# Projecting the first two tiles of a hybrid decoder step in one stage, with a first tile of 272 columns

## The chip, the cores and the metric

The kernel runs on all 8 cores of one Trainium2 chip. Every core runs the same program on its own share: one of the 8 prompt sequences and 16 of the 128 samples. No core waits for another. The metric is the device time of the slowest core, in microseconds (us); less is better.

## What is computed

A prompt sequence of 2048 tokens with 16 learned tokens ahead, 2064 in all, and 16 samples of 8 tokens (128 tokens), go through two decoder layers. Layer 0 mixes tokens by a gated delta rule, layer 1 by pooling over windows. Behind each mixer stands a gated feed-forward block with a short causal convolution. Cut to what matters:

```python
def gdn_mixer(h, conv_prev, S0, ...):                 # layer 0, D_MODEL = 1024
    proj = jnp.einsum('bld,de->ble', h, w_in)         # q, k, v, z: 4 x 1024 columns, and 16 logits
    qkv_c, conv_new = causal_dwconv(conv_prev, qkv, conv_w)      # width 4
    qkv_c = jax.nn.silu(qkv_c)
    q = l2norm(q) * (GDN_DK ** -0.5); k = l2norm(k)   # 8 heads of 128
    beta = jax.nn.sigmoid(b_logit); g = -jnp.exp(A_log) * jax.nn.softplus(a_logit + dt_bias)
    o, S = gated_delta_rule(q, k, v, g, beta, S0, chunk)
    o = o * lax.rsqrt(jnp.mean(o * o, axis=-1, keepdims=True) + EPS) * norm_w * jax.nn.silu(z)
    return jnp.einsum('ble,ed->bld', o, w_out), conv_new, S

def gated_delta_rule(...):                            # per chunk: T = (I + strict lower part)^-1
    v_new = U_c - W_c @ S
    o = qd_c @ S + A_c @ v_new
    S = S * gt_c + kd_c.T @ v_new                     # S goes from chunk to chunk

def conv_ffn(h, prev, w_up, conv_w, conv_b, w_down):  # D_FF = 2816
    u = jnp.einsum('bld,df->blf', h, w_up)
    a, b = (causal_dwconv(prev, u, conv_w)[0] + conv_b) split in two
    return jnp.einsum('blf,fd->bld', jax.nn.silu(a) * b, w_down)

x = x + gdn_mixer(rmsnorm(x));  x = x + conv_ffn(rmsnorm(x))     # layer 0
x = x + pool_mixer(rmsnorm(x)); x = x + conv_ffn(rmsnorm(x))     # layer 1
y = rmsnorm(x)
```

The states of the convolutions, of the pooling and of the delta rule go in for the samples and come out for both.

## The kernel before

**Tiles.** Activations stand with features on the partitions and tokens in columns. The tokens are cut into six tiles (`TILES`). Tile 0 has 400 columns in chunks of 16, 128, 128 and 128; tiles 1 to 4 have 384 in three chunks; tile 5, the last, has one prompt chunk of 128 and the 128 sample tokens. A weight is used for one tile at a time, so every tile loads all weights again.

**Stages.** A tile k goes through the projection P (16 pieces of weights, 32 items of 8 matmuls: 24 of q, k, v with convolution, 8 of z), the decay factors (`pe_decay` and its like, parts 0 to 3), the delta rule (`pe_chunk`, in steps named by `chunk_schedule`), the output projection O (64 matmuls of L1707), up 0 (352 of L1041), down 0 (176 of L1454), the mix of layer 1, up 1 and down 1. In the main loop of each engine stage A of tile k is O, up 0 and down 0 (called its first half here), B is the mix of tile k together with the projection of tile k + 2, and C is up 1 and down 1 (its layer-1 half). The delta rule of tile j is woven into C of tile j - 2 and A of tile j - 1, step by step, by `woven` and `parts`; that of tile 1 stands in A of tile 0 alone; that of the last tile, which has no C of its own beside other work, in C of tile 3 and A, B and C of tile 4. It has 190 steps for three chunks; for the last tile 162, 61 of them for its prompt chunk.

**The front.** Ahead of the loop each engine does, one after the other: load and norm of tile 0, projection 0, decay 0, the delta rule of tile 0 (`first_schedule`) with load and norm of tile 1 woven in, projection 1, decay 1. `first_schedule` runs chunks 1, 2 and 0 side by side up to the states of chunk 1 (149 steps), and then the inversion of chunk 3 with what is left of chunks 1 and 2 beside it, and the end of chunk 3.

**Weights.** A piece is 2048 columns of bf16 (1408 in down stages) in a ring `WS` of `NW` = 10 slots. The first time it comes from `wts` in f32 through GpSimd's queue, which converts (L806, `pool_weight`). A third of the pieces of O, U and D is written back to `w16` in tile 0, 1 and 2 each (L827 in `sp_weight`) and read as bf16 through SP's queue from then on (L840); until then it is read as f32. The projection's pieces are read as f32 in tile 0 and for nine pieces of tile 1; all 16 and the mixer's map are converted from DRAM to DRAM (L814, `pool_convert`) during tile 0's delta rule and read as bf16 then. A slot is loaded again when TensorE has used it (`piece_wait`) and its write-back, if any, has landed. Each engine works in its own order; waits are on semaphores (`Sig`).

**PSUM and the vector work.** The projection's items go through five banks (`R_P`). ScalarE does the last tap (L1089) and tap 2 (L1093) of an item, VectorE the others (L1152), GpSimd adds tap 2 (L1002), ScalarE applies Silu (L1074).

## Time and profile before

| | us |
|---|---|
| device time, median of 3 runs | 2128.51 (2109.41 to 2216.39) |
| the profiled execution's own time | 2110.72 |
| span of its slowest core (core 4) | 2108.9 |
| spans of the 8 cores | 2092.9 to 2108.9 |
| granted TensorE clock, mean of a core | 0.920 to 0.926 |
| TensorE busy (matmuls) | 1770.7 (84%) |
| VectorE busy | 1404.4 (67%) |
| ScalarE busy | 1168.6 (55%) |
| GpSimd busy | 933.2 (44%) |
| in the chain that ended last: TensorE, VectorE, ScalarE | 56%, 14%, 11% |

All rows are of core 4. Matmuls are pipelined, so a busy TensorE is not TensorE at its peak; DMA's share is that of 16 engines, and a little over 1 where all are full.

### The profile page before, as it was taken

To read this page: it belongs to the slowest core of one execution; us is meant where nothing else is said; L and a number is where in the kernel's file an instruction comes from. 1 tells how busy PE (TensorE), PEld (TensorE's weight loads), DVE (VectorE), ACT (ScalarE), POOL (GpSimd) and SP (SyncE) were. 2 spreads that over 40 slices of the span, in tenths; PEclk is the share of its full clock that TensorE was granted. 3 is DMA by queue.
4 is the path that set the end of the run, shared out by engine and by line. 5 is a ranking of instruction groups with operands and counts; after the bars stand their busy time and mean duration, and the time that the engine had idled before them with its cause. 6 is when DMAs were issued, how large, how long until landed. Compare 5 with 4: busy or idle time off the path is not lost.

```text
span 2108.9 us, 46766 instructions; the slowest of 8 cores (2092.9 to 2108.9 us)
## 1 busy us (share of the span) xinstructions
PE 1770.7 (84%) x14974; PEld 1141.0 (54%) x14974; DVE 1404.4 (67%) x2546; ACT 1168.6 (55%) x2479; POOL 933.2 (44%) x1134
## 2 busy tenths in 40 slices
PE   6775888887898798889989899989689886899877
PEld 2554545553565455456555456556556554457756
DVE  4535657658775677785776785785875684766575
ACT  4543646636753655863664774673674661535444
POOL 4722445427553356554345553244232244553352
PEclk9766889999999999999999999999799997999978
DMA  9983497664999877788958577777345547589844
GB/s 178 176 97 61 97 182 152 107 185 114 180 176 192 223 151 234 162 176 198 248 137 260 142 184 200 193 186 245 121 137 182 173 150 256 196 298 329 261 146 142
DMA packets 120491, 381.02 MB, mean 181 GB/s; under 512 B 12976, under 2 KB 26416, under 8 KB 119472
## 3 DMA queue, kind: packets, MB, share of 16 engines
q1 hardware_dynamic: 91632, 277.91, 39.6%
q0 software_dynamic: 28624, 100.14, 31.6%
q8 instruction: 129, 2.11, 0.4%
q14 instruction: 106, 0.87, 0.2%
HBM read 420.32 MB, written 70.90 MB: 233 GB/s over the span
## 4 chain that ended last, share of the span: by engine, by line
PE 56%; DVE 14%; issue 12%; ACT 11%; POOL 4%; DMA 2%; DVEq 0%; ACTq 0%; SPq 0%; POOLq 0%
PE pb L1041 24%; PE pb L1454 13%; DVE arena L1152 6%; PE pb L1707 3%; PE pb L1032 2%; ACT arena L1367 1%; DVE U L1622 1%; PE pb L932 1%; PE pb L1876 1%; DVE U L950 1%; PE pb L1887 1%; PE pb L1043 1%; DVE arena L2064 1%; ACT arena L1381 1%; PE pb L1894 1%
## 5 line engine op out<-in xcount | busy, mean ns | idle before, releaser
L1041 PE MATMUL pb<-U,WS 128*128 128x386 bf16 (+5 forms) x5376 | 959.9, 319 | 68.3 <-DVE arena L1152 48.1
L1152 DVE SCALAR_TENSOR_TENSOR arena<-pb,vecs_sb,arena 128x384 f32<-128x384 f32 (+3 forms) x1398 | 799.4, 598 | 197.7 <-ACT arena L1367 101.0
L1041 PEld LDWEIGHTS pb<-U,WS 128*128 128x128 bf16 x5376 | 514.2, 100 | 376.5 <-issue 127.8
L1367 ACT ACTIVATE arena<-pb,vecs_sb 128x384 f32<-128x384 f32 (+2 forms) x528 | 344.7, 658 | 265.3 <-PE pb L1041 239.8
L1431 POOL TENSOR_TENSOR arena<-arena 128x384 bf16<-128x384 f32 (+2 forms) x264 | 240.8, 912 | 439.2 <-ACT arena L1381 339.6
L1454 PE MATMUL pb<-arena,WS 128*128 128x384 bf16 (+2 forms) x2112 | 377.2, 323 | 8.3 <-POOL arena L1433 5.7
L1983 ACT ACTIVATE arena<-pb 128x256 bf16<-128x256 f32 (+1 forms) x447 | 176.8, 420 | 260.5 <-PE pb L1894 87.0
L1454 PEld LDWEIGHTS pb<-arena,WS 128*128 128x128 bf16 x2112 | 197.2, 99 | 108.0 <-issue 14.1
L806 POOL DMA_DIRECT2D WS<-wts x185 | 107.2, 582 | 221.3 <-DVE arena L1152 62.5
L913 POOL TENSOR_TENSOR U<-xT 128x384 bf16<-128x384 f32 (+2 forms) x96 | 78.3, 816 | 211.5 <-DVE xT L1490 186.7
L2085 DVE TENSOR_TENSOR arena<-pb,msk 128x256 bf16<-128x256 f32 x230 | 93.7, 424 | 86.4 <-PE pb L1876 83.9
L1490 DVE TENSOR_TENSOR xT<-pb,xT 128x384 f32<-128x384 f32 (+2 forms) x96 | 51.6, 538 | 146.9 <-PE pb L1454 146.4
L921 ACT ACTIVATE U<-xT 128x384 bf16<-128x384 f32 (+2 forms) x96 | 48.2, 503 | 177.3 <-DVE xT L1490 99.0
L1002 POOL TENSOR_TENSOR arena<-arena 128x384 f32<-128x384 f32 (+1 forms) x90 | 91.2, 1015 | 98.2 <-DVE arena L1152 90.8
L1381 ACT ACTIVATE arena<-arena 128x384 f32<-128x384 f32 (+2 forms) x264 | 132.8, 504 | 2.1 <-DVE arena L1152 1.3
L1043 PE MATMUL pb<-U,WS 128*128 128x128 bf16 x896 | 123.2, 236 | 0.0
L1563 POOL TENSOR_TENSOR arena<-arena 128x384 f32<-128x384 f32 (+18 forms) x128 | 102.4, 831 | 23.7 <-DVE arena L1592 20.9
L1074 ACT ACTIVATE arena<-arena 128x384 bf16<-128x384 f32 (+2 forms) x144 | 71.0, 493 | 47.9 <-POOL arena L1002 37.6
L1043 PEld LDWEIGHTS pb<-U,WS 128*128 128x128 bf16 x896 | 94.7, 106 | 0.4 <-issue 0.3
L1089 ACT ACTIVATE arena<-pb,vecs_sb 128x384 f32<-128x384 f32 (+2 forms) x144 | 81.8, 568 | 11.8 <-PE pb L1041 9.6
L1646 PE MATMUL pb<-U,arena 128*128 128x384 bf16 (+2 forms) x96 | 30.5, 385 | 68.3 <-DVE U L1622 27.9
L1032 PE MATMUL pb<-U,WS 128*128 128x384 bf16 (+2 forms) x384 | 75.0, 345 | 9.7 <-DVE arena L1152 6.4
(222 smaller groups left out, 2351.6 us busy)
## 6 DMA issues: line engine op xcount, KB each, us to landing
WS<-w SPq DMA_DIRECT2D x261, 512.0 KB, 5.5
WS<-wts POOLq DMA_DIRECT2D x123, 512.0 KB, 9.5
WS<-w SPq DMA_DIRECT2D x130, 352.0 KB, 4.2
w<-WS SPq DMA_DIRECT2D x48, 512.0 KB, 8.6
WS<-wts POOLq DMA_DIRECT2D x62, 352.0 KB, 6.3
w<-WS SPq DMA_DIRECT2D x32, 352.0 KB, 5.8
w<-wts POOLq DMA_DIRECT2D x17, 512.0 KB, 17.1
xT<-xin SPq DMA_DIRECT2D x16, 384.0 KB, 14.9
```

Of the source, the lines that this page charges most:

```text
L806: pool.e.dma_start(out=self.WS[:, n % NW, 0:c], in_=self.wts[W_BASE[stage] + i, :, 0:c]).then_inc(*self.S["wp%d" % (n % NW)].mark(n))
L1032: i = pe.e.matmul(pb[:, 0:n], lhsT=w[:, kc, c0:c0 + 128], rhs=xn[:, kc, 3:n + 3], start=(kc == 0), stop=(kc == 7))
L1041: i = pe.e.matmul(pb[:, 0:nP + H], lhsT=w, rhs=xn[:, 0:nP + H], start=(kc == 0), stop=(kc == 7), skip_group_check=st.last)
L1043: i = pe.e.matmul(groups(pb, nP + H, 16, H)[:, :, H:], lhsT=w, rhs=S8(xn[:, nP + H:nP + H + 128]), start=False, stop=(kc == 7), skip_group ...
L1152: return dve.e.scalar_tensor_tensor(out=acc, in0=pb[:, tap:tap + n], scalar=w, in1=acc, op0=ALU.mult, op1=ALU.add)
L1367: act.e.activation(out=self.acc(k, sg, s), in_=pb[:, 2:2 + st.wide(2)], func=AF.Identity, bias=self.vcol(fcb, fc), scale=self.vcol(fcw, 2 ...
L1381: act.e.activation(out=self.gate(k, sg, i), in_=self.acc(k, sg, 2 * i), func=AF.Silu).then_inc(*S["silu"].mark(k, sg, i))
L1431: ins = pool.e.tensor_tensor(out=h[:, 0:st.nP], in0=sa[:, 0:st.nP], in1=acc[:, 0:st.nP], op=ALU.mult)
L1454: ins = pe.e.matmul(pb[:, 0:n], lhsT=w[:, j, :], rhs=b["hT"][:, i, 0:n], start=(i == 0), stop=(i == 21))
L1563: e.e.tensor_tensor(out=sl(dst, lo, WW), in0=sl(src, lo, WW), in1=sl(src, lo - sh, WW - sh), op=ALU.add).then_inc(*S[mine].mark(k, g, dc, ...
L1983: cp = lambda out, in_, sc=1.0: act.e.activation(out=out, in_=in_, func=AF.Copy, scale=sc)
L2085: tt(out=out, in0=h3(P()[0:L, 0:nh * L2], L2), in1=m, op=ALU.mult).then_inc(*mark(k, "A", j, "-" + name))
```

## The change

Tile 0 becomes 272 columns (chunks of 16, 128 and 128), tiles 1 to 4 stay at 384, and the last tile gets two prompt chunks: 256 prompt columns and 128 of samples. The projections of tiles 0 and 1 run as one stage: in step t each engine does item t of tile 0 and item t - 6 (`LAG`) of tile 1, with tile 1's load and norm in steps 1 to 5 (`FRONT_LOADS`). Both use the same pieces; a piece is loaded once, written back to `w16` from the ring, and the conversions but that of the mixer's map fall away. Tile 0 has buffers of its own for q, k, v and z (`Q0`) and for its decay factors (`b0`); the room comes from the ring, which has 7 slots, and from the widths. Decay 0 stands in the last steps of the joint stage, decay 1 among the first steps of tile 0's delta rule. The delta rule of tile 1 stays in A of tile 0. That of the last tile has 223 steps: 62 in C of tile 3, then 72, 26 and 63 in A, B and C of tile 4 (before 45, 52, 19 and 46). The samples' states get seven buffers, four of them in `Q0`. The diff, cut to its core:

```diff
-R_FIRST_A, R_FIRST_B = ((0,), (4, 5), (2, 3), (4, 5)), ((6, 7), (0, 1), (6, 7), (0, 1))
+R_FIRST_A, R_FIRST_B = ((0,), (4, 5), (2, 3)), ((6, 7), (0, 1), (6, 7))
+R_FIRST_LG, R_FIRST_DECAY = ((1,), (7,)), ((2, 3), (6, 7))
...
-NW = 10
-NSS = 6
+NW = 7
+NSS, NSS_EARLY = 7, 4
...
-TILES = [ST((16, 128, 128, 128), 0, False)] + [ST((128, 128, 128), 400 + 384 * i, False) for i in range(4)] + [ST((128,), 1936, True)]
+TILES = [ST((16, 128, 128), 0, False)] + [ST((128, 128, 128), 272 + 384 * i, False) for i in range(4)] + [ST((128, 128), 1808, True)]
 NTL = len(TILES)
-TW = 400
-NJ = 4
+TW = 384
+NJ = 3
...
-P_ROWS = 2 * P_MIXED[11]
+LAG, FRONT_G, FRONT_T = 6, 12, 24
+FRONT_LOADS = {1: (0, 1), 2: (2, 3, 4, 5), 3: (6, 7), 4: (8, 9, 10, 11), 5: (12, 13, 14, 15, 16)}
...
-    put(1, "P")
...
-def first_schedule(jobs):
-
-    a0, a1, a2, a3 = [[("A", j, s) for s in a_steps(levels(job))] for j, job in enumerate(jobs)]
+def first_steps(jobs):
+
+    a0, a1, a2 = [[("A", j, s) for s in a_steps(levels(job))] for j, job in enumerate(jobs)]
     third = a0 + [("B", 0, s) for s in B_STATE + B_OUT]
-    out = []
+    lead, rest = [], []
     for i in range(len(a1)):
-        out += [a1[i], a2[i]] + third[i:i + 1]
-    out += third[len(a1):] + [("B", 1, s) for s in B_STATE]
-    beside = [("B", 2, "v0"), ("B", 1, "sq"), ("B", 2, "v1"), ("B", 1, "ms"), ("B", 2, "S0"), ("B", 1, "rs"), ("B", 2, "S1"), ("B", 1, "on"), ("B", 1, "t")]
-    beside += [("B", 2, s) for s in ["o0", "o1"] + B_OUT]
-    for i, s in enumerate(a3):
-        out += [s] + beside[i:i + 1]
-    return out + [("B", 3, s) for s in B_STATE + B_END]
+        lead += [a1[i], a2[i]] + third[i:i + 1]
+    lead += third[len(a1):] + [("B", 1, s) for s in B_STATE]
+    for s, late in zip(B_STATE[0:4], B_OUT[0:4]):
+        rest += [("B", 2, s), ("B", 1, late)]
+    return lead, rest + [("B", 1, "t"), ("B", 2, "o0"), ("B", 2, "o1")] + [("B", 2, s) for s in B_END]
+
+
+def front_order(steps):
+
+    out = [0] * steps
+    return out[:FRONT_G] + ["G"] + out[FRONT_G:FRONT_T] + ["T"] + out[FRONT_T:]
...
+        self.place.update({(1, "P", i): self.place[0, "P", i] for i in range(W_LEN["P"])})
...
+    def of(self, k):
+
+        return self.b if k else self.b0
...
+        self.Q0 = self.sb("Q0", [128, 32 * TILES[0].NT], BF16)
...
+        b["SS32"] = [self.Q0[:, 2048 * i:2048 * i + 2048].bitcast(F32).rearrange("p (h v) -> p h v", v=128) for i in range(NSS_EARLY)]
...
-        for _ in self.pe_proj(pe, 0, None):
-            pass
-        pe.wait_ge(S["iniD"], "idb")
-        self.pe_decay(pe, 0, 1)
-        self.pe_decay(pe, 0, 2)
+        first, second = self.pe_proj(pe, 0, None), self.pe_proj(pe, 1, None)
+        for t in range(32 + LAG):
+            for s in FRONT_LOADS.get(t, ()):
+                self.pe_load(pe, 1, s)
+            if t < 32:
+                next(first)
+            if t >= LAG:
+                next(second)
+            if t == 33:
+                pe.wait_ge(S["iniD"], "idb")
+                self.pe_decay(pe, 0, 1)
+            if t == 35:
+                self.pe_decay(pe, 0, 2)
         self.pe_decay(pe, 0, 3)
-        weave((self.pe_load(pe, 1, s) for s in range(LOAD_SLOTS)), side[0], LOAD_SLOTS, len(self.sched[0]), 0, 0)
-        for _ in self.pe_proj(pe, 1, None):
-            pass
         self.pe_decay(pe, 1, 1)
-        self.pe_decay(pe, 1, 2)
-        self.pe_decay(pe, 1, 3)
+        pe.wait_ge(S["silu"], 1, "P", 23)
+        for who in self.front:
+            if who == "G":
+                self.pe_decay(pe, 1, 2)
+            elif who == "T":
+                self.pe_decay(pe, 1, 3)
+            else:
+                next(side[who])
...
-        for _ in self.pool_proj(pool, 0, None):
-            pass
+        first, second = self.pool_proj(pool, 0, None), self.pool_proj(pool, 1, None)
+        for t in range(32 + LAG):
+            for s in FRONT_LOADS.get(t, ()):
+                self.pool_load(pool, 1, s)
+            if t < 32:
+                next(first)
+            if t >= LAG:
+                next(second)
         pool.wait_ge(S["cst"], 0)
         pool.wait_ge(S["iniD"], "nexpA")
         pool.wait_ge(S["msk"], 0)
         self.pool_decay(pool, 0)
-        weave((self.pool_load(pool, 1, s) for s in range(LOAD_SLOTS)), side[0], LOAD_SLOTS, len(self.sched[0]), 0, 0)
-        for _ in self.pool_proj(pool, 1, None):
-            pass
-        self.pool_decay(pool, 1)
+        self.pool_convert(pool, W_BASE["M"])
+        pool.wait_ge(S["zpe"], 1, "ss")
+        for who in self.front:
+            if who == "T":
+                self.pool_decay(pool, 1)
+            elif who != "G":
+                next(side[who])
...
-        sp.wait_ge(S["up"], 0, "P", P_ROWS)
+        sp.wait_ge(S["ldx03"], 0)
         self.sp_rows(sp, 1)
-        for _ in self.sp_proj(sp, 0, None):
-            pass
-        for _ in side[0]:
-            pass
-        for _ in self.sp_proj(sp, 1, None):
-            pass
+        self.sp_keep(sp, 0)
+        for i in p_order(0):
+            self.sp_weight(sp, self.place[0, "P", i])
+        for who in self.front:
+            if who not in ("G", "T"):
+                next(side[who])
...
-            q.wait_ge(S["up"], k, "P", 2 * i + 1)
+            q.wait_ge(S["up"], max(k, 1), "P", 2 * i + 1)
...
-        return k == 0 or i in P_MIXED[:NW - 1] and k == 1 if stage == "P" else k <= kept_in(W_BASE[stage] + i)
+        return k <= kept_in(W_BASE[stage] + i)
...
-        return stage != "P" and k == kept_in(W_BASE[stage] + i)
+        return k == kept_in(W_BASE[stage] + i)
...
+    def sp_keep(self, sp, n):
+
+        if n >= len(self.order) or not self.kept(n):
+            return
+        S = self.S
+        k, stage, i = self.order[n]
+        slot = n % NW
+        c = 1408 if stage[0] == "D" else 2048
+        sp.wait_ge(S["wp%d" % slot], n)
+        sp.e.dma_start(out=self.w16[W_BASE[stage] + i, :, 0:c], in_=self.WS[:, slot, 0:c]).then_inc(*S["ws%d" % slot].mark(n))
...
-        if stage == "P":
-            sp.wait_ge(S["cw"], W_BASE["M"])
-        else:
-            home = self.place[kept_in(p), stage, i]
-            sp.wait_ge(S["ws%d" % (home % NW)], home)
+        home = self.place[kept_in(p), stage, i]
+        sp.wait_ge(S["ws%d" % (home % NW)], home)
...
-                if idx % 2 == 0:
+                if idx % 2 == 0 and k:
...
+                    if k < 2 and fc >= 3:
+                        act.wait_ge(S["silu"], k, "P", fc - 3)
...
+        n = 3 * k + i % 3 if sg == "P" and k < 2 else i % 6
...
-            pb = self.ring.take(pe, R_LG, (k, "lg"), S["zd"], k, "epsq")
+            pb = self.ring.take(pe, R_LG if k > 1 else R_FIRST_LG[k], (k, "lg"), S["zd"], k, "epsq")
...
-        pace = len(self.sched[k]) // 18
-        for step, (part, j, name) in enumerate(self.sched[k]):
-            if k == 0 and step % pace == pace - 1 and step // pace < 17:
-                self.pool_convert(pool, (P_MIXED + (W_BASE["M"],))[step // pace])
+        for part, j, name in self.sched[k]:
```

TensorE at the start of the program, before: the norm of tile 0 (the first row), then all of projection 0 (rows of 400 and 403 columns), then decay 0.

```order
L932 MATMUL pb<-U,ones_m 128x400 x8
L1032 MATMUL pb<-U,WS 128x400 x16
L1041 MATMUL pb<-U,WS 128x403 x128
L1032 MATMUL pb<-U,WS 128x400 x16
L1041 MATMUL pb<-U,WS 128x403 x64
L1032 MATMUL pb<-U,WS 128x400 x32
L1162 MATMUL pb<-wba_sb,U 128x16 x32
L1173 MATMUL pb<-ones,arena 128x1 x64
```

The same place in the changed kernel: norm of tile 0, three items of tile 0 (16 and 8 matmuls), the norm of tile 1, four items of tile 0, and then the two tiles in turn.

```order
L992 MATMUL pb<-U,ones_m 128x272 x8
L1092 MATMUL pb<-U,WS 128x272 x16
L1101 MATMUL pb<-U,WS 128x275 x8
L992 MATMUL pb<-U,ones_m 128x384 x8
L1101 MATMUL pb<-U,WS 128x275 x32
L1092 MATMUL pb<-U,WS 128x384 x8
L1101 MATMUL pb<-U,WS 128x275 x8
L1092 MATMUL pb<-U,WS 128x384 x8
L1101 MATMUL pb<-U,WS 128x275 x8
L1101 MATMUL pb<-U,WS 128x387 x8
L1101 MATMUL pb<-U,WS 128x275 x8
L1101 MATMUL pb<-U,WS 128x387 x8
```

Tile 1's norm and projection have moved ahead of tile 0's decay and delta rule, and between its items stand those of tile 0.

SP's queue at the start, before: vectors, rows of tile 0, constants, rows of tile 1 (which wait for item 23 of projection 0), then bf16 loads of projection pieces and the first write-backs.

```order
L752 DMA vecs_sb<-vecs 128x513
L858 DMA xT<-xin 128x800 x4
L754 DMA cst<-consts 128x1032
L858 DMA xT<-xin 128x2x384 x4
L840 DMA WS<-w 128x2048 x7
L827 DMA w<-WS 128x2048 x3
```

In the changed kernel the rows of tile 1 (`xT<-xin 128x768`) wait only for tile 0's rows, and 19 write-backs follow, 16 of them of projection pieces.

```order
L809 DMA vecs_sb<-vecs 128x513
L918 DMA xT<-xin 128x2x272 x4
L811 DMA cst<-consts 128x1024
L918 DMA xT<-xin 128x768 x4
L885 DMA w<-WS 128x2048 x19
```

The seven loads of projection pieces are gone, and the rows of tile 1 are one run of 768 elements in a partition where they were two of 384.

TensorE in the last tile, at the end of up 1 and the start of down 1, before (128x130 is the prompt with its halo, 128x16x8 the samples):

```order
L1041 MATMUL pb<-U,WS 128x130
L1043 MATMUL pb<-U,WS 128x16x8
L1041 MATMUL pb<-U,WS 128x130
L1043 MATMUL pb<-U,WS 128x16x8
L1454 MATMUL pb<-arena,WS 128x256 x55
L932 MATMUL pb<-U,ones_m 128x256
L1454 MATMUL pb<-arena,WS 128x256 x11
L932 MATMUL pb<-U,ones_m 128x256
```

And in the changed kernel, in the same place:

```order
L1101 MATMUL pb<-U,WS 128x258
L1103 MATMUL pb<-U,WS 128x16x8
L1101 MATMUL pb<-U,WS 128x258
L1103 MATMUL pb<-U,WS 128x16x8
L1515 MATMUL pb<-arena,WS 128x384 x55
L992 MATMUL pb<-U,ones_m 128x384
L1515 MATMUL pb<-arena,WS 128x384 x11
L992 MATMUL pb<-U,ones_m 128x384
```

The number of matmuls is the same; the prompt's go from 130 to 258 columns and those of the down stage from 256 to 384.

## Rows read from the trace of the kernel before

**Rows 1.** Busy us (count) per stretch by engine, PEclk, DMA share, GB/s: the front

```profile
0.00:22.90 22.90, 3.31 (x9) 0.89 (x9) 0.81 (x2) 4.57 (x8) 12.87 (x30) 1.00 0.91 187
22.90:73.30 50.40, 49.06 (x256) 25.22 (x257) 38.21 (x66) 38.83 (x80) 31.64 (x40) 1.00 1.03 174
73.30:83.40 10.10, 3.84 (x102) 3.44 (x103) 1.71 (x10) 4.92 (x15) 4.75 (x15) 0.75 1.02 195
83.40:162.80 79.40, 58.43 (x703) 45.91 (x704) 35.63 (x72) 30.17 (x91) 28.08 (x29) 0.61 0.84 110
162.80:211.30 48.50, 25.29 (x285) 19.96 (x284) 28.94 (x38) 16.43 (x40) 13.76 (x11) 0.61 0.35 66
211.30:223.50 12.20, 5.95 (x51) 4.64 (x50) 4.73 (x8) 3.98 (x8) 0.00 (x0) 0.50 0.00 0
223.50:268.70 45.20, 45.03 (x263) 25.52 (x262) 33.15 (x55) 37.45 (x80) 27.22 (x33) 0.94 0.62 137
268.70:278.30 9.60, 3.26 (x79) 3.04 (x78) 1.68 (x10) 4.27 (x13) 3.96 (x14) 0.72 1.05 173
```

**Rows 2.** The same view: tile 0's first half, its up 1 and its down 1

```profile
278.30:469.30 191.00, 160.56 (x1440) 100.87 (x1439) 121.62 (x208) 101.01 (x201) 79.99 (x85) 0.94 0.74 148
537.80:616.90 79.10, 73.72 (x592) 44.24 (x593) 63.80 (x119) 56.61 (x102) 44.08 (x58) 0.98 1.02 178
616.90:664.00 47.10, 43.26 (x414) 28.40 (x410) 22.01 (x37) 17.37 (x37) 22.80 (x25) 1.00 0.96 181
```

**Rows 3.** The same view: halves of tiles 1 to 4, then the last tile

```profile
664.00:811.70 147.70, 127.15 (x1031) 79.50 (x1031) 97.35 (x173) 82.22 (x154) 56.49 (x64) 0.95 0.86 202
996.40:1137.10 140.70, 127.27 (x1031) 79.14 (x1030) 97.81 (x173) 82.82 (x155) 51.33 (x54) 0.96 0.77 211
1198.20:1320.00 121.80, 112.80 (x1003) 72.37 (x999) 83.40 (x154) 72.48 (x138) 50.31 (x56) 0.99 0.71 187
1458.60:1525.10 66.50, 44.14 (x488) 37.58 (x489) 55.31 (x104) 38.06 (x136) 31.18 (x42) 0.82 0.52 184
1525.10:1634.50 109.40, 102.54 (x787) 63.47 (x788) 68.26 (x131) 65.02 (x119) 34.66 (x40) 0.97 0.49 155
1634.50:1762.00 127.50, 115.25 (x817) 69.64 (x817) 80.78 (x142) 70.11 (x114) 39.10 (x36) 0.97 0.55 177
1800.40:1911.90 111.50, 104.65 (x665) 57.09 (x665) 78.88 (x136) 45.62 (x77) 53.87 (x42) 0.98 0.82 271
1923.30:1970.30 47.00, 46.39 (x705) 43.77 (x705) 39.36 (x84) 38.16 (x139) 15.91 (x36) 0.96 0.88 292
1970.30:1997.00 26.70, 23.64 (x183) 18.96 (x183) 8.59 (x20) 6.07 (x20) 5.98 (x12) 0.87 0.81 248
1997.00:2025.20 28.20, 6.82 (x25) 2.73 (x25) 19.24 (x55) 4.84 (x10) 20.10 (x43) 0.55 0.24 96
```

**Rows 4.** TensorE's waits in tile 0's first half: total us, times, longest; the largest

```profile
PE pb L1887 <- ACT arena L1983: 6.0, 6, 2.4
```

**Rows 5.** DMA issues in 60:63 and in 1890:1912: count, KB, median us to landing

```profile
xT<-xin SPq DMA_DIRECT2D x4, 384.0 KB, 22.7
...
WS<-w SPq DMA_DIRECT2D x9, 512.0 KB, 12.1
```

**Rows 6.** Groups by form: busy us, mean ns of one, idle before; VectorE taps, ScalarE

```profile
L1152 DVE SCALAR_TENSOR_TENSOR arena<-pb,vecs_sb,arena 128x384 f32<-128x384 f32 x920 | 538.8, 612 | 139.8 <-ACT arena L1367 76.8 <-ACT arena L1089 22.0 <-ACT arena L1093 3.7
L1152 DVE SCALAR_TENSOR_TENSOR arena<-pb,vecs_sb,arena 128x288 f32<-128x288 f32 x176 | 84.2, 514 | 17.1 <-ACT arena L1367 7.6 <-DVE arena L1152 0.5
...
L1089 ACT ACTIVATE arena<-pb,vecs_sb 128x384 f32<-128x384 f32 x96 | 55.2, 575 | 7.2 <-PE pb L1041 7.2
L1089 ACT ACTIVATE arena<-pb,vecs_sb 128x304 f32<-128x304 f32 x24 | 12.3, 513 | 2.2
```

**Rows 7.** Timeline of TensorE in tile 0's delta rule: start us, us, [idle before]

```profile
123.87 2.59 PE L932 MATMUL pb<-U,ones_m 128*128 128x384 bf16 x8
...
144.67 0.28 PE L1923 MATMUL pb<-S,SSown 128*16 128x128 bf16 x1 [3.64 <-issue]
```

183 lines of the change are left out of this document (100 added, 83 removed).

## The prediction

> **What bounds the kernel now.** I read first the busy time by stretches, cut where TensorE's main lines change (projection L1041 and L1032, the O stage L1707, up L1041, down L1454), then TensorE's waits, the groups by form, and the transfers. The start is the weak part. It takes 278.3 us before tile 0's O stage: load (to 22.9), projection 0 (50.4), decay 0 (10.1), the delta rule of tile 0 (79.4 until three of its four chunks are through their states, 48.5 for the fourth chunk alone, 12.2 for its states and outputs), projection 1 (45.2) and decay 1 (9.6) [rows 1]. In the delta rule of tile 0 TensorE is granted 0.5 to 0.61 of its clock and is busy for 89.7 of 140.1 us; no engine is full. From then on TensorE is busy for 84 to 94% of most stretches [rows 2, 3], its waits in tile 0's first half are waits on links of the delta-rule chain, the largest 6.0 us in total, and none is on a weight [rows 4]. DMA is the second limit: its share is 1.02 in tile 0's up stage of layer 1 and 0.96 in the down stage after it [rows 2].
>
> **The front, step by step.** The order shows one stage in which an item of tile 0 (8 matmuls of 272 or 275 columns) stands before one of tile 1 (8 of 384 or 387).
>
> Rows of tile 1. TensorE does three items of tile 0 and then the eight norm matmuls of tile 1; ScalarE does one item and then tile 1's squares. Both need all of tile 1's rows, which SP now issues once tile 0's last rows have landed. Before, four such transfers took 22.7 us in the median when pieces kept the queues full [rows 5]; there each had two short runs in a partition, now one of 768 elements. Seven pieces (524 KB each) and 3.5 MB of rows (656 columns of 1024 in f32), vectors and constants are in line. DMA moved 187 GB/s to 22.9 us, where 4.3 MB thus landed, and 174 GB/s after [rows 1]; the 7.2 MB end at 40 us. So the stage goes on at about 40, not at 22.9 (bounds: 33, rows ahead of the pieces, and 46, rows as slow as before). The Trainium skill, "DMA: Bandwidth & Descriptors", section on queues and rings, says that each DMA engine takes the queue rows that have work in turn, a packet from each. By that rule longer runs help the rows and they would be near 33; without it 46. I take what lies between.
>
> Two projections together. Projection 1 took 45.2 us with TensorE busy all along and ScalarE for 37.5 [rows 1]. ScalarE's first operation of an item costs 575 ns at 384 columns and 513 at 304 [rows 6], so about 488 at 272: a factor of 0.85, or 38.4 us. TensorE alone would want 45.2 x 272/384 = 32.0. I take 38.4, as ScalarE then serves both tiles: 83.6 us in all, to 123. Decay 0 (10.1 us) lies beside tile 1's last items, with some function-table changes and its last transposes behind; I give 7 us until the first chunk step, at 130. Decay 1 (9.6 us) moves in between chunk steps and costs 2.
>
> The delta rule. Its first part, 149 steps, was 79.4 us. It loses tile 1's norm matmuls (2.59 us in a row, [rows 7]) and eight normalisations and squares, some 4 us on the chain, and a part of its stops on "issue" (the longest 3.64 us, [rows 7]) that fell in the time of the 16 conversions now gone (I take 3 us); it gains decay 1's 2. That is 71, to 201. The fourth chunk's 48.5 us are gone; what is left is like the 12.2 us of the last chunk's states and outputs, plus outputs of the chunk ahead that had been hidden under the fourth chunk: 18. The O stage starts at 220 and not at 278.3: **-58** (bounds -44 and -74).
>
> **Tile 0, 272 columns for 400.** At 2.4 GHz, 128 columns are 53.3 ns. Its stages O, up 0 and down 0 (the first half, 191.0 us, [rows 2]) have 64 + 352 + 176 matmuls of that width: 31.6 us. The 190 chunk steps of tile 1 beside it stay. TensorE waits more on them when less lies between; I take **-26** (bounds -16 and -32). The mix has narrower operations on GpSimd and VectorE: **-4**. The layer-1 half (up 1 and down 1, 126.2 us, [rows 2]) would give 528 x 53.3 = 28 us if only TensorE counted. But every piece there is read as f32. DMA was full, moving 178 GB/s: 22 up pieces in 79.1 us, 3.6 us each, a third of them also written back. TensorE would want one each 2.7 us ((79.1 - 18.8) / 22). The pieces cannot come faster, so the stage runs on what was loaded ahead and on DMA, and the ring is now seven pieces and not ten, so three fewer are there at its start (about 3 x 3.6 = 11 us less of a lead). **-10** (bounds +8 and -28). Wait for wait, TensorE's stops on weights begin here.
>
> **What comes back.** The last tile has 256 prompt columns for 128, so 384 for 256 in all. Its own stages hold nothing beside them, and an up stage is 47.0 us with TensorE busy for 46.4, for 352 pairs of 130 and 128 columns: 133.5 ns a pair, against 107.5 of columns [rows 3]. A pair of 258 and 128 adds 53.3 ns: 18.8 us for each up stage, 9.4 for each down stage, 3.4 for O: 59.8. The mix there (28.2 us, [rows 3], a chain of GpSimd and VectorE) gets about 4 longer, and the last norm and stores 2; I take off 4 for down stages, where TensorE idles for 3 us of 26.7. **+62** (bounds +52 and +70). ScalarE and VectorE follow: 352 pairs at 187 ns are 66 us, and VectorE's 88 taps go from 514 to about 650 ns each, 57 us, extrapolated from the forms of 288 and 384 [rows 6]. "TensorE: Matmul & The Clock Gate" in the Trainium skill gives, in its section on 56 ns, columns over 2.4 GHz and 2.5 ns for each warm matmul, 112.5 ns for the old pair; the trace has 133.5. If the rest is a floor of each small matmul, the wide one loses it, and the pair would grow by 44 ns: 6 us less than I take.
>
> The moved chunk. It has 61 steps, added to the 162 beside the late stages. Where 88 steps stand in a layer-1 half it is 121.8 us, where 45 stand 109.4: 0.29 us a step; with 102 a first half is 140.7, with 52 127.5: 0.26 [rows 3]. From the other side, 592 and 528 matmuls of 160 ns leave 46 and 37 us of such halves to the chunk steps, for three jobs, 0.45 us for each of 61 steps. **+20** (bounds +16 and +27). The projection of the last tile stands in a stage of 66.5 us in which VectorE is busy for 55.3 [rows 3]; its 72 taps go from 304 to 432 columns, 1.1 ns a column more, with TensorE's wider matmuls (64 and 192 of them) in the same place: **+9** (bounds +4 and +14).
>
> The sample's states. Sixteen states of 512 KB come in and go out in the last 48 chunk steps. Those were 46 of tile 4's layer-1 half and the 2 before; now that half has 63, so they fall in the last three quarters. DMA has 0.82 there and 0.88 after [rows 3], and weights landed 12.1 us after their issue at its end [rows 5]; a down piece is used each 1.7 us (16 in 26.7 us), and six ahead are 10 us. So late weights are likely in tile 4's down and tile 5's O stage: **+11** (bounds 0 and +22).
>
> Other edits I cost at nothing: the 9 f32 and 7 bf16 loads of tile 1 and 16 conversions, all of which were hidden; the 16 write-backs of projection pieces take their place, 0.5 MB each in a stage in which DMA has room after 40 us (16 pieces and 16 write-backs, 16.8 MB at 174 to 187 GB/s, are 93 us, and the last piece is wanted near 110). If that cover fails, each us of delay is a us of the front.
>
> **Sum.** -58 - 26 - 4 - 10 = -98 and +62 + 20 + 9 + 11 = +102: +4 on the profiled execution's 2110.7 us, **2115 us**. That execution is 0.8% below the median of the three runs, 2128.5, and close to the lowest, 2109.4. Under 2% either way can't be told from no change here.
>
> **Rivals.**
> - *The front pays and the end is cheap (faster).* The rows arrive at 33, both projections run at TensorE's 77 us, tile 0 gives its full columns at -32 and -20, and the late job costs 16 with no state traffic in the way: -72 - 32 - 4 - 20 + 56 + 16 + 6 + 2 = -48, 2063. For it: TensorE is near 90% busy in nearly all stretches, so columns moved are neutral and the front is net. Against it: DMA at 1.02. Chance 0.15.
> - *The ring of seven starves TensorE (slower).* A kept piece holds its slot until its write-back has landed, and GpSimd and SP issue in order, so a blocked slot holds up the next loads. If so, tile 0's first half is DMA-bound too (its 26 are lost), its second is 8 longer, tile 1's first half, with DMA at 0.86, loses 8, and the late states cost 22: +4 + 26 + 18 + 8 + 11 = +67, 2178; it decides from about 38 us of such waits over my sum. For it: a lead of six is 10 to 22 us of TensorE's time and landings took 12.1. Against it: no wait on weights anywhere now. Chance 0.15.
> - *The stages balance (my forecast).* Chance 0.70.
>
> **Numbers.** The terms' bounds add to -66 and +77 if all go one way; as they are mostly independent, 8 in 10 lie within about 38 of the sum, 2075 to 2155, which takes in the milder part of both rivals. Faster by over 2% 0.16, within 0.68, slower 0.16.
>
> **What would show it.** Right: O of tile 0 near 220 us; TensorE idle between some 25 and 40 us for tile 1's rows; a joint projection of 80 to 85 us from there; tile 0's first half near 165 us for 191.0 and second near 116, with waits on loads of WS, which there were none of before; last tile near 259 us for 197; tile 5's projection stage near 75. Wrong if: the first chunk step comes before 118 or after 140; the layer-1 half of tile 0 falls below 105 (DMA was no limit); waits on WS appear in tiles 1 to 3; or up stages of the last tile are not 62 to 67 us.

## The result and the profile after the change

| | before | changed |
|---|---|---|
| device time, median (20 runs each) | 2110.82 us | 2103.11 us |
| ratio to before, 95% interval | | 0.9958, 0.9938 to 0.9978 |
| span of core 4 in the profiled execution | 2108.9 us | 2096.3 us |

The median of before in the section ahead of the prediction, 2128.5, was that of three runs; over 20 it is 2110.8, close to the execution whose rows were read. In some runs of either kernel one half of the cores is granted a lower clock and the time is up to 8% longer; the ratios here and below leave these runs out. The change gains 0.4%, little, but clear of zero. The forecast was 2115 (+4 us on that execution), "within 2%": the time lies well inside the range, the direction is the other one. Measured is -12.6 on core 4's span. The forecast set 98 us of gain against 102 of cost; measured are 87 and 74. Both sides were too large, by 11 and by 28 us, and that the sum is off by only 17 is in part luck.

Stretches of the changed kernel, core 4; columns as in [rows 1]. The front first (to be set beside [rows 1]):

```profile
24.90:41.00 16.10, 7.83 (x30) 3.33 (x30) 2.95 (x8) 4.43 (x8) 3.41 (x5) 0.86 1.03 265
41.00:126.50 85.50, 78.94 (x575) 50.73 (x576) 65.05 (x131) 72.95 (x171) 51.25 (x68) 0.95 0.79 169
126.50:130.80 4.30, 2.21 (x73) 2.00 (x70) 0.62 (x4) 4.02 (x8) 2.45 (x11) 0.76 1.06 239
130.80:219.20 88.40, 61.77 (x761) 49.62 (x759) 45.28 (x88) 35.56 (x106) 24.54 (x26) 0.62 0.11 22
```

TensorE's timeline at the start of the joint stage (start, us, what, idle before):

```profile
29.77 1.11 PE L1101 MATMUL pb<-U,WS 128*128 128x275 bf16 x8
32.74 0.49 PE L992 MATMUL pb<-U,ones_m 128*128 128x384 bf16 x2 [1.86 <-POOL U L973]
37.10 0.80 PE L992 MATMUL pb<-U,ones_m 128*128 128x384 bf16 x2 [3.87 <-POOL U L973]
40.10 0.80 PE L992 MATMUL pb<-U,ones_m 128*128 128x384 bf16 x2 [2.20 <-POOL U L973]
41.05 0.80 PE L992 MATMUL pb<-U,ones_m 128*128 128x384 bf16 x2 [0.15 <-POOL U L973]
```

What TensorE waits for here is GpSimd's squares of tile 1, and GpSimd waits for the rows (25 to 130 us):

```profile
POOL U L973 <- DMA xT<-xin: 14.9, 3, 9.2
```

So the stage goes on at 41. TensorE is then busy for 78.9 of the 85.5 us of the joint projection, and the first chunk step comes at 130.8.

Tile 0's first half, its up 1, its down 1 and tile 1's O stage (beside [rows 2]):

```profile
219.20:386.60 167.40, 133.78 (x1429) 103.61 (x1429) 103.95 (x203) 91.36 (x197) 73.47 (x86) 0.90 0.78 152
...
455.90:529.70 73.80, 58.17 (x594) 45.03 (x593) 50.94 (x118) 48.92 (x101) 35.85 (x55) 0.95 1.03 183
529.70:577.10 47.40, 37.99 (x407) 30.48 (x408) 22.10 (x37) 16.99 (x38) 23.80 (x29) 0.93 1.04 195
577.10:601.50 24.40, 16.17 (x126) 9.63 (x125) 10.21 (x23) 7.21 (x18) 6.06 (x9) 0.86 1.01 218
```

Tile 3's layer-1 half, tile 4's first half, mix and layer-1 half, and the last tile's O, up 0, down 0 and mix (beside [rows 3]):

```profile
1446.80:1557.20 110.40, 106.83 (x889) 67.73 (x890) 71.99 (x136) 70.32 (x131) 36.50 (x41) 0.99 0.46 154
1557.20:1682.50 125.30, 119.87 (x920) 74.25 (x921) 92.86 (x157) 60.68 (x117) 45.08 (x39) 0.95 0.49 165
1682.50:1718.20 35.70, 14.91 (x136) 8.77 (x133) 21.90 (x35) 8.95 (x20) 24.80 (x29) 0.63 0.45 154
1718.20:1839.60 121.40, 112.09 (x789) 61.40 (x790) 82.55 (x145) 45.68 (x79) 62.38 (x46) 0.97 0.86 279
1841.30:1856.70 15.40, 12.27 (x73) 6.90 (x73) 9.79 (x19) 5.34 (x9) 4.50 (x5) 0.97 1.00 338
1856.70:1922.10 65.40, 65.09 (x705) 57.67 (x706) 56.03 (x91) 50.05 (x150) 22.89 (x40) 0.95 0.65 210
1922.10:1951.80 29.70, 29.70 (x185) 17.77 (x182) 6.41 (x11) 3.72 (x9) 5.86 (x9) 1.00 0.75 237
1951.80:1988.50 36.70, 9.53 (x27) 2.84 (x26) 24.99 (x55) 5.80 (x10) 26.20 (x43) 0.54 0.13 44
```

Cut at the first matmul of each O stage and at the first and last of each up and down stage, core 4 (us):

| part | before | changed | difference | forecast |
|---|---|---|---|---|
| until O of tile 0 | 278.3 | 219.2 | -59.1 | -58 |
| tile 0, first half | 186.8 | 167.4 | -19.4 | -26 |
| tile 0, mix and projection 2 | 72.7 | 69.3 | -3.4 | -4 |
| tile 0, layer-1 half | 126.1 | 121.2 | -4.9 | -10 |
| tiles 1, 2 and first half of tile 3 | 792.8 | 792.4 | -0.4 | 0 |
| projection of the last tile | 68.4 | 77.3 | +8.9 | +9 |
| moved chunk: tile 3 layer 1, tile 4 first half and mix | 275.3 | 271.4 | -3.9 | +20 |
| tile 4, layer-1 half | 111.5 | 123.1 | +11.6 | +11, with tile 5's O |
| last tile | 197.0 | 255.0 | +58.0 | +62 |

The +20 was for all 61 steps of the moved chunk; 44 of them stand in that row and 17 in the next. With this in mind the row cost 24 us less than forecast. The two halves of tile 0 gave 12 us less, and the last tile cost 4 less.

### The profile page after: what moved, and what is told of

It is laid out like the page before. It is cut to its first block, busy times and chain, and to the rows that moved or that the text cites. A ratio compares the mean times of both kernels' runs of the same rounds, so it can differ in the third digit from the quotient of the medians.

```text
span 2098.0 us, 46780 instructions; the slowest of 8 cores (2088.2 to 2098.0 us)
## 1 busy us (share of the span) xinstructions
PE 1765.4 (84%) x14974; PEld 1166.3 (56%) x14974; DVE 1404.2 (67%) x2546; ACT 1157.0 (55%) x2471; POOL 918.4 (44%) x1109
## 4 chain that ended last, share of the span: by engine, by line
PE 57%; DVE 11%; issue 10%; ACT 10%; DMA 7%; POOL 3%; DVEq 0%; ACTq 0%; SPq 0%; POOLq 0%
PE pb L1101 26%; PE pb L1515 13%; DVE arena L1215 4%; PE pb L1768 3%; DMA WS<-wts 3%; PE pb L1103 2%; DMA xT<-xin 2%; PE pb L1092 2%; PE pb L992 1%; PE pb L1948 1%; DVE U L1010 1%; ACT arena L1428 1%; PE pb L1937 1%; DVE U L1683 1%; DMA w<-WS 1%
## 5 line engine op out<-in xcount | busy, mean ns | idle before, releaser
L1101 PE MATMUL pb<-U,WS 128*128 128x386 bf16 (+5 forms) x5376 | 969.9, 320 | 55.2 <-DVE arena L1215 34.2
L1515 PE MATMUL pb<-arena,WS 128*128 128x384 bf16 (+1 forms) x2112 | 377.8, 322 | 9.7 <-DMA WS<-w 5.0
L1515 PEld LDWEIGHTS pb<-arena,WS 128*128 128x128 bf16 x2112 | 195.5, 99 | 111.0 <-issue 15.6
L973 POOL TENSOR_TENSOR U<-xT 128x384 bf16<-128x384 f32 (+1 forms) x96 | 78.6, 819 | 222.0 <-DVE xT L1551 177.9
L1103 PE MATMUL pb<-U,WS 128*128 128x128 bf16 x896 | 164.8, 232 | 0.0
L981 ACT ACTIVATE U<-xT 128x384 bf16<-128x384 f32 (+1 forms) x96 | 48.4, 504 | 200.0 <-DVE xT L1551 119.8
L1551 DVE TENSOR_TENSOR xT<-pb,xT 128x384 f32<-128x384 f32 (+1 forms) x96 | 51.6, 537 | 153.5 <-PE pb L1515 153.4
L1624 POOL TENSOR_TENSOR arena<-arena 128x384 f32<-128x384 f32 (+19 forms) x128 | 101.8, 825 | 23.5 <-DVE arena L1653 19.4
L1134 ACT ACTIVATE arena<-arena 128x384 bf16<-128x384 f32 (+1 forms) x120 | 60.5, 505 | 42.5 <-POOL arena L1062 30.9
L992 PE MATMUL pb<-U,ones_m 128*128 128x384 bf16 (+1 forms) x192 | 53.2, 348 | 36.2 <-POOL U L973 30.5
L1092 PE MATMUL pb<-U,WS 128*128 128x384 bf16 (+1 forms) x384 | 71.8, 330 | 13.2 <-DVE arena L1215 6.6
```

The costliest lines, as they stand in the source:

```text
L1092: i = pe.e.matmul(pb[:, 0:n], lhsT=w[:, kc, c0:c0 + 128], rhs=xn[:, kc, 3:n + 3], start=(kc == 0), stop=(kc == 7))
L1101: i = pe.e.matmul(pb[:, 0:nP + H], lhsT=w, rhs=xn[:, 0:nP + H], start=(kc == 0), stop=(kc == 7), skip_group_check=st.last)
L1103: i = pe.e.matmul(groups(pb, nP + H, 16, H)[:, :, H:], lhsT=w, rhs=S8(xn[:, nP + H:nP + H + 128]), start=False, stop=(kc == 7), skip_group ...
L1515: ins = pe.e.matmul(pb[:, 0:n], lhsT=w[:, j, :], rhs=b["hT"][:, i, 0:n], start=(i == 0), stop=(i == 21))
L1624: e.e.tensor_tensor(out=sl(dst, lo, WW), in0=sl(src, lo, WW), in1=sl(src, lo - sh, WW - sh), op=ALU.add).then_inc(*S[mine].mark(k, g, dc, ...
```

## Experiments

Single stages are compared, on core 4 where no other is named; where no ratio is given, one profiled execution stands against one. Where its code is the same, most stages away from tile 0 repeat within 1 us between profiles, many within 0.3. Four stretches scatter more: tile 0's first half (162.2 to 167.4 us over six kernels that have it alike), its layer-1 half with tile 1's O stage, which DMA fills (145.6 to 151.6), tile 1's up 0 (85.5 to 87.9, on other cores up to 95.8) and tile 4's down 1 (41.5 to 43.7, on other cores 39.7 to 45.5).

**What the joint stage is worth.** Two kernels put the projections back in the old order. The first still writes the pieces back from the ring:

```diff
     put(0, "P")
+    put(1, "P")
...
-            q.wait_ge(S["up"], max(k, 1), "P", 2 * i + 1)
+            q.wait_ge(S["up"], k, "P", 2 * i + 1)
...
+        weave((self.pe_load(pe, 1, s) for s in range(LOAD_SLOTS)), side[0], LOAD_SLOTS, len(self.sched[0]), 0, 0)
+        for _ in self.pe_proj(pe, 1, None):
+            pass
```

> The changed kernel with the two projections one after the other again, in the order of the kernel before (projection 0, decay 0, delta rule of tile 0 with tile 1's load in it, projection 1, decay 1), and tile 1's pieces read again as bf16; tiles, ring and buffers stay as changed. It parts the joint stage from the new widths. My working: removal of the fourth chunk is 48.5 - 6 = 42 of the 59 us gained at the front, the joint stage the rest. Expected: O of tile 0 starts at 233 to 240 instead of 219 (278 before), total +12 to +22 on the changed kernel, so slower than the kernel before by 0 to 10 us. Rival: the stall for tile 1's rows (10 us) eats what the joint stage gives: O at 219 to 225 and no difference.

Ratio to before 1.0132 (1.0096 to 1.0168). O of tile 0 starts at 250.0, 31 us later than in the changed kernel. Projection 0 and the delta rule, and GpSimd's waits in projection 0:

```profile
24.50:97.40 72.90, 44.79 (x263) 29.39 (x264) 29.71 (x66) 32.53 (x80) 23.38 (x35) 0.81 1.03 233
107.40:195.70 88.30, 62.64 (x759) 49.37 (x760) 46.41 (x89) 35.66 (x102) 24.84 (x20) 0.64 0.07 10
```

```profile
POOL WS L826 <- DMA w<-WS: 30.0, 5, 20.0
```

Projection 0 is 72.9 us for 272 columns; it was 50.4 for 400. GpSimd, which issues the f32 loads in order, waited 30.0 us for write-backs to free a slot. So this kernel prices two things. The second converts in DRAM again:

```diff
-        return k == kept_in(W_BASE[stage] + i)
+        return stage != "P" and k == kept_in(W_BASE[stage] + i)
...
+            if k == 0 and step % pace == pace - 1 and step // pace < 17:
+                self.pool_convert(pool, (P_MIXED + (W_BASE["M"],))[step // pace])
```

> As the kernel with the projections apart, but the projection's pieces are converted from DRAM to DRAM during tile 0's delta rule, as before the change, and not written back from the ring. In the apart kernel projection 0 took 72.9 us at 272 columns (50.3 before at 400), which I put down to slots held by write-backs in a ring of seven. If that is so, projection 0 is 50 us here (DMA-bound, no shorter than before in spite of 272 columns), the O stage of tile 0 starts at 226 to 231 instead of 250, and the joint stage by itself is worth 7 to 12 us of the 59 and the fourth chunk the rest. Rival: projection 0 is slow for another reason and stays near 70: O at 245 or later.

```profile
24.60:73.90 49.30, 37.61 (x263) 26.25 (x264) 30.02 (x66) 32.44 (x80) 26.64 (x41) 0.97 1.03 179
83.90:179.80 95.90, 64.90 (x759) 51.59 (x760) 46.54 (x89) 35.81 (x102) 32.47 (x36) 0.59 0.84 100
```

Projection 0 is 49.3 us with TensorE busy for 37.6: bound by DMA (1.03) whatever the columns. O starts at 233.6, a little above what was expected, since the delta rule takes 95.9 us here and 88.3 without the 16 conversions beside it. So of the 59 us at the front 45 come from the shorter tile 0 (above all its fourth chunk), and 14 from the joint stage, of which up to 8 are the conversions gone (42 and 14 in the mean of the 8 cores).

**Where tile 1's rows hold TensorE up.**

```diff
-LAG, FRONT_G, FRONT_T = 6, 12, 24
-FRONT_LOADS = {1: (0, 1), 2: (2, 3, 4, 5), 3: (6, 7), 4: (8, 9, 10, 11), 5: (12, 13, 14, 15, 16)}
+LAG, FRONT_G, FRONT_T = 8, 12, 24
+FRONT_LOADS = {3: (0, 1), 4: (2, 3, 4, 5), 5: (6, 7), 6: (8, 9, 10, 11), 7: (12, 13, 14, 15, 16)}
```

> The changed kernel with tile 1's load two steps later in the joint stage and LAG 8 for 6. TensorE stood from 31 to 41 us for tile 1's rows; here it has two more items of tile 0 (4.6 us) in that time. If TensorE or ScalarE bounds the rest of the stage, the first step of the delta rule (130.8) comes at 125 to 127 and the whole is 4 to 6 us faster. Rival: each piece is held for two steps longer in a ring of seven and its successor's load starts later; the stage is then bound by pieces and the first step comes at 130 to 140.

The rival holds: the first chunk step comes at 138.4. TensorE's waits from 28 to 138 us show it; the changed kernel has no wait on `WS` in its joint stage.

```profile
PE pb L992 <- POOL U L973: 7.6, 3, 4.3
PE pb L1101 <- DMA WS<-wts: 4.4, 2, 2.4
...
PE pb L1092 <- DMA WS<-wts: 2.9, 2, 2.4
```

**The ring of seven.**

```diff
-NW = 10
+NW = 7
```

> The kernel before with a ring of 7 slots for 10 and nothing else (6 of tile 1's projection pieces are then read as f32 for 9). It prices the ring, on which my slower rival rested. Balance theory: no waits on weights but in tile 0's layer-1 half, +2 to +6 us there and in tile 1's O stage (in the changed kernel that stage is 24.4 us for 15.8), total +2 to +10 on the kernel before. Starving theory: tile 0's first half and tile 1's first half lose 8 to 20 each, total +25 or more.

Ratio to before 0.999 (0.9973 to 1.0007): three slots fewer cost nothing. Yet on some cores it moves time. On core 2, where this shows most, tile 1's O stage goes from 15.8 to 22.7 us and its up 0 from 94.7 to 88.7. Cores 0 and 3 have O at 21.3 and 18.2, the other five at 15.8 to 16.3, as before. In the changed kernel all eight have it, at 22.0 to 26.3 (on core 4 +8.6, and up 0 -6.5), so the ring alone gives a part of it and the narrower tile 0 is likely the rest, which no run parts. What is late is not a weight. GpSimd's waits from tile 0's down 1 to tile 1's O, in this kernel (core 2) and in the changed one (core 4), and what TensorE waits for in tile 1's O of the changed one:

```profile
POOL WS L806 <- DMA w<-WS: 18.1, 5, 9.8
```

```profile
POOL WS L863 <- DMA w<-WS: 22.9, 5, 10.8
...
PE pb L992 <- POOL arena L973: 6.2, 1, 6.2
```

GpSimd stands in its queue for a slot whose write-back is under way (before, 3.4 us of this on core 4 and none on core 2), its squares (L973) behind it come late, and TensorE waits 6.2 us for those. Over the eight cores of the changed kernel these waits are 19.5 to 28.4 us and 3.9 to 7.3. Up 0 then has less to wait for and gives it back: on core 2 TensorE stood 8.4 us once for ScalarE in the chunk chain before, and 2.0 with the short ring.

**Do tile 0's columns count?** Its up matmuls of both layers widened again, the extra columns read from zeros:

```diff
+                if k == 0:
+                    ins = pe.e.matmul(pb[:, 0:386], lhsT=w[:, ab, kc, :], rhs=xn[:, kc, 0:386], start=(kc == 0), stop=(kc == 7))
+                else:
+                    ins = self.pe_shifted(pe, st, 2, pb, w[:, ab, kc, :], xn[:, kc, :], kc)
```

> The changed kernel with tile 0's up matmuls of both layers 386 columns wide instead of 274 (the 112 more columns are read from zeros and not used), 352 matmuls in each of two stages, 16.4 us of TensorE each at 2.4 GHz. My step said that columns count in the first half and not in the layer-1 half, which is bound by DMA (share 1.03). DMA theory: up 0 grows by 10 to 16 us, up 1 with down 1 and tile 1's O stage together by 0 to 5. Chain theory (TensorE waits for the links of the delta rule, in both): both grow by less than 8. If TensorE bounds both: 16 each.

```profile
217.80:391.00 173.20, 145.15 (x1429) 100.83 (x1429) 104.16 (x203) 91.92 (x197) 73.36 (x86) 0.92 0.78 146
...
460.30:535.40 75.10, 69.40 (x594) 43.63 (x593) 52.03 (x117) 49.42 (x101) 37.10 (x57) 1.00 1.02 179
```

The first half grows by 6 to 10 us for 16.4 of columns: in the mean of the 8 cores it is 172.2 us, against 162.5 to 165.9 in the six kernels with narrow matmuls (core 4: 173.2 against 162.2 to 167.4). Up 1, down 1 and tile 1's O together take 151.5 us, the upper end of the scatter of unchanged code (in the mean of the cores 149.6 against 145.2 to 148.8); in up 1 TensorE is busy for 69.4 us and not 58.2 in nearly the same time. So columns in that half are worth at most about a third of their time, and in the first half 0.4 to 0.6 of it. DMA at 1.02 to 1.04 over 145 us is what bounds it by the profile; no run took traffic away, so against the chunk chain as the bound that is argued and not shown.

**Why the moved chunk was free.** ScalarE's table loads (a change between the functions Exp or Ln and Silu) in tile 4's up 0, before and then changed:

```profile
L1381 ACT ACT_TABLE_LOAD x6 | 7.7, 1283 | 0.1
L2003 ACT ACT_TABLE_LOAD x4 | 5.1, 1283 | 0.1
L2033 ACT ACT_TABLE_LOAD x1 | 1.3, 1283 | 0.0
```

```profile
L1442 ACT ACT_TABLE_LOAD x1 | 1.3, 1283 | 0.0
```

Eleven loads, 14.1 us of ScalarE, and now one. L2003 is the Exp of the steps g0, g1, d0, d1 that open a chunk. In the kernel before the samples' four fell in up 0, between Silus; with 61 steps more ahead of them they fall in the down stage, and those of the second prompt chunk where tile 3's down 1 meets tile 4's O, one load for all four. Up 0 went from 80.5 to 67.6 us, O and down 0 grew by 11. First the kernel before, with nothing but the shares shifted:

```diff
+        if j == 5:
+            return [(3, "C", 62), (4, "A", 35), (4, "B", 19), (4, "C", 46)]
```

> The kernel before with 62 of the last tile's 162 delta-rule steps in tile 3's layer-1 half and 35 in tile 4's first half, for 45 and 52; 19 and 46 after that stay. No chunk is moved, nothing is added. The samples' four Exp steps leave tile 4's up 0, where the kernel before has 11 of ScalarE's table loads (1.28 us each) and the changed kernel 1; about 12 loads of the whole kernel fall away. Table theory (it is the place of these steps, not their number, that costs): tile 3's layer-1 half 0 to 3 us longer, tile 4's first half 10 to 14 shorter, so 8 to 12 us of what the changed kernel shows in these stages can be had without it. Step theory (0.26 to 0.29 us a step): +5 and -4.5, sum 0.

```profile
1526.90:1637.00 110.10, 106.40 (x873) 67.33 (x874) 71.54 (x136) 70.01 (x131) 36.57 (x41) 0.98 0.50 156
1637.00:1755.90 118.90, 110.88 (x754) 65.94 (x753) 79.34 (x138) 50.21 (x92) 37.27 (x35) 0.96 0.65 205
```

Tile 4's first half falls from 127.3 to 118.9 us, up 0 in it from 80.5 to 66.3; tile 3's layer-1 half stays (110.1 for 109.4, with 17 steps more). With the mix, the three stretches of the moved chunk go from 275.3 to 266.6 us, without moving a chunk, and from there to 271.4 in the changed kernel. Then the reverse in the changed kernel:

```diff
+        if j == 5:
+            return [(3, "C", 46), (4, "A", 88), (4, "B", 26), (4, "C", 63)]
```

> The changed kernel with 46 of the last tile's 223 delta-rule steps in tile 3's layer-1 half (62) and 88 in tile 4's first half (72); the numbers in tile 4's B and layer-1 half stay. Table theory: the moved chunk cost nothing because its four Exp steps, and those of the samples, now fall outside tile 4's up 0, whose ScalarE table loads fell from 11 to 1 (1.28 us each). Here the four Exp steps of the second chunk fall in up 0 again between Silus: 8 to 9 loads there, up 0 from 67.7 to 78 us or so, tile 3's half 4 us shorter, tile 4's first half 12 to 15 longer. Step theory (a step costs 0.26 to 0.29 us wherever it stands): tile 3's half 4.5 shorter, tile 4's first half 4.5 longer, up 0 at 70.

Tile 4's up 0 has 5 loads for 1 and takes 72.9 us for 67.6; tile 3's up 1 has 10 for 8 and takes 77.1 for 73.0, with 16 steps fewer in that half. The two halves together take 3.4 us more for the same steps (111.3 and 127.8; 5.6 in the mean of the 8 cores). The direction is that of the table theory, the size between a third and 0.6 of what was expected. In up 0 only 4 loads came back, not 7 or 8: the trace has three of the second chunk's four Exp steps before the first Silu of the stage, and only the fourth between two.

**Taking the loads away.** If a table load costs its time in an up stage, steps with Exp should go in groups. Four kernels hold a step back in `weave` until its group can follow it at once:

```diff
+            if names[done][0] == "A" and names[done][2] in ("g0", "d0") and want < min(done + 2, steps):
+                break
             next(side)
```

> The changed kernel with the Exp steps of every chunk done in pairs (g0 with g1, d0 with d1) when the delta rule is woven in, so that no Silu of the up stage stands between the two of a pair. Table theory: 4 loads fewer in each chunk's start that lies in an up stage; up stages of tiles 1 to 3 go from 8 or 9 table loads to 4 or 5, and each gets 3 to 5 us shorter, 7 such stages: -20 to -30 us in all. Rival: up stages are bound by VectorE and TensorE, ScalarE's loads lie in its idle time: 0 to -5 us; the pairs hold TensorE up on a bank for up to 1 us each: up to +10.

Ratio to before 1.0012 (0.9993 to 1.0031), about 11 us worse than the changed kernel. Up 1 of tile 1 and the down 1 behind it, and TensorE's largest wait in that down 1:

```profile
784.80:859.90 75.10, 70.20 (x598) 43.56 (x595) 62.55 (x120) 53.77 (x101) 39.50 (x51) 1.00 0.96 194
860.00:910.20 50.20, 43.38 (x398) 29.32 (x394) 25.89 (x34) 16.14 (x34) 19.25 (x19) 0.93 0.79 160
```

```profile
PE pb L1995 <- DVE arena L2167: 6.1, 1, 6.1
```

Up 1 has 2 loads fewer (6 for 8) and is 2.2 us shorter (75.1 for 77.3, on all eight cores alike): a load there costs 1.1 us of the stage. Down 1, where Silus are rare and a group saves no time, is 6.2 us longer by one wait of 6.1 us: TensorE's transposes of the first chunk's normalised output (L1995), whose steps stand between those held back of the second. Next, the outputs woven in elsewhere, with larger groups:

```diff
-            if i >= 1 and late:
+            if late and i in (0, 1, 3, 4, 5):
...
+            n = 2 if names[done][1] == 0 else 3
+            if names[done][0] == "A" and names[done][2] in ("g0", "d0") and want < min(done + n, steps):
+                break
```

> The changed kernel with the outputs of the chunk ahead placed among a chunk's first steps as g0, sq, g1, ms, d0, d1, rs, and groups (g0, sq, g1) and (d0, d1, rs) woven in without a main item between: about 94 table loads of ScalarE for 107 (the pair kernel had 101). The two loads that the pair kernel saved gave 2.3 us in each of the layer-1 up stages of tiles 0 to 2, and its two down stages with +5 to +6 us had a wait for VectorE, whose outputs stood between. Table theory: 1.15 us for each load that falls away in an up stage, 13 loads: -12 to -15 us on the changed kernel. Rival: what is saved is lost in waits on the outputs' chain, as in the pair kernel's down stages: 0 to +10.

Ratio to before 1.001 (0.9992 to 1.0029). Fourteen loads fewer (93 for 107; on core 0), up 1 again 2.1 us shorter, but up 0, with 7 loads for 9, between 1.4 shorter and 1.4 longer, and down 1 still 5 longer. With the same order of outputs, but larger groups:

```diff
+            n = 4 if names[done][1] == 0 else 7
+            if names[done][0] == "A" and names[done][2] == "g0" and want < min(done + n, steps):
+                break
```

> As trio, but g0 to rs (seven steps) in one group, and the four Exp steps of a first chunk in one: about 84 loads, 23 fewer than the changed kernel. TensorE, which has two banks for these steps, must wait at d0 until ScalarE has come to g0. Table theory alone: -25 us. Bank theory: TensorE's in-order queue stops 2 to 4 us at each of some 17 groups, which eats the gain: 0 to +30.

Ratio to before 1.0042 (1.0026 to 1.0058): 83 loads for 107 and slower than either kernel. Down 0 of tile 4 is 5.2 us longer, down 1 of tiles 1 and 2 by 2.9 and 2.6 (core 0). Fewer table loads are no gain by themselves. The last of these keeps only what gave something, the pairs of a tile's first chunk, in tiles 1 to 4:

```diff
+            if names and names[done][:2] == ("A", 0) and names[done][2] in ("g0", "d0") and want < min(done + 2, steps):
+                break
```

> The changed kernel with only the pairs (g0, g1) and (d0, d1) of a tile's first chunk woven in together, in tiles 1 to 4 (these lie in the layer-1 up stages of tiles 0 to 2). In the pair and trio kernels these stages lost 2 table loads and 2.1 to 2.3 us each where DMA doesn't bound them, and the loss of 5 to 6 us came from the second chunk's pairs in the down stages, which stand apart here. Table theory: -2.2 us in up 1 of tiles 1 and 2, 0 to -2 in that of tile 0 (DMA-bound), nothing elsewhere: -4 to -6 us, ratio to the kernel before 0.993 to 0.995. Rival: the down stages lose their 5 us here too, as what they wait for is the first chunk's chain, started a step later: +4 to +6.

```profile
781.00:856.10 75.10, 70.13 (x597) 43.53 (x594) 62.51 (x120) 53.75 (x101) 39.53 (x51) 1.00 0.91 193
856.10:900.10 44.00, 40.65 (x399) 27.69 (x396) 20.60 (x34) 16.00 (x34) 19.25 (x19) 1.00 0.93 178
```

Up 1 is 2.2 us shorter in tiles 1 and 2 and down 1 unchanged at 44.0, as expected. In the whole kernel that drowns: ratio to before 0.996 (0.9945 to 0.9975), not to be told from the changed kernel's 0.9958.

The Trainium skill, "ScalarE: Activation LUTs", section "What ACT_TABLE_LOAD costs", has the load at 1283 ns, which is the mean in every row above, and 1380 ns of drain on top for each change; two loads fewer would then be an estimated 5.3 us of ScalarE. They gave 2.2 us here, and ScalarE stands idle for 0.1 us in all before the six loads of the first row above, so in these stages no drain shows beside the load.

**The samples' states.**

```diff
+        if j == 5:
+            return [(3, "C", 62), (4, "A", 87), (4, "B", 26), (4, "C", 48)]
```

> The changed kernel with 87 of the last tile's delta-rule steps in tile 4's first half (72) and 48 in its layer-1 half (63), so that the samples' states come in and go out over the whole of that half and not in its last three quarters. That half is 121.4 to 125 us for 109.9 before. State-traffic theory: up 1 79.9 stays, down 1 (41.5 to 45, waits for weights) goes to about 37 as before, tile 5's O stage (15.4) to 12: -8 to -10, and the 15 steps cost tile 4's first half 0 to 4. Step theory: up 1 with down 1 are 4 us shorter, tile 4's first half 4 longer, nothing else moves. Neither: steps in this half are free and only columns count (tile 5's O 15.4 stays).

Down 1 of tile 4 falls from 41.5 to 35.9 us (on core 0 from 45.1 to 35.4), but tile 4's mix grows from 35.8 to 41.2 (35.7 to 43.4), and its first half, with 15 steps more, from 125.3 to 127.8. Nothing is won: tile 4 as a whole is 2 us longer. TensorE's wait for weights in the changed kernel's down 1 of tile 4, which is 0.5 us here, and its wait in this kernel's mix:

```profile
PE pb L1515 <- DMA WS<-w: 3.2, 3, 1.6
```

```profile
PE pb L1709 <- DMA arena<-w: 20.5, 1, 20.5
```

The mixer's map now stands in SP's queue behind the states, which come earlier; it lands 15.6 us after its issue and not 6.2. Tile 5's O stays at 15.4 us, and up 1 at 79.5. So of tile 4's +11.6 us some 5 are state traffic that makes weights late in down 1; the 4.0 of tile 5's O are its columns, as costed. The other 6.3 us are in up 1 (73.6 to 79.9). Taking 15 steps out did not shorten it, so their number alone is not the cause there; what is stays open.

This kernel also gives the price of a step where nothing else differs: 15 steps more in tile 4's first half, with the same table loads in each of its stages, cost 2.5 us, 0.17 a step (3.4 us, 0.23 a step, in the mean of the 8 cores).

## Why the prediction held, and where it did not

- **The front, right in total and nearly so in its parts.** Rows at 41 (40 forecast), joint projection 85.5 us (83.6; I took ScalarE as its bound), first chunk step at 130.8 (130), O at 219.2 (220). TensorE, not ScalarE, was the busier there (78.9 and 73.0 of 85.5). The delta rule was 88.4 us for 89: the first part ends and the last chunk's states begin at 199.9 (201), and what is left takes 19.3 us (18). Part of that is luck. The terms as written, 79.4 less 4 and 3 and plus 2, make 74 us (72 if the 2.6 of norm matmuls come on top of the 4) and not the 71 that was summed; and the conversions, taken at 3, cost 7.6 over the delta rule, between the two kernels with the projections apart. The two slips nearly cancel.
- **Tile 0's first half: 6.6 us less gained than forecast.** The term of 31.6 us of columns of which 26 reach the end was mis-sized; -19.4 on core 4. The kernel with wide matmuls gives 6 to 10 of 16.4 us, 0.4 to 0.6 of the columns' time; -19.4 of 31.6 is 0.6, where I took 0.8.
- **Tile 0's layer-1 half: half of what was forecast, and the wrong sign to look for.** -4.9 for -10, within -28 to +8. That columns count for little there is shown by the wide matmuls; that DMA is the reason is argued from its share. That TensorE's stops on weights begin here is wrong: it waited 1.0 us for one. The short ring shows in GpSimd's queue, and through it in tile 1's O stage, and costs nothing in sum. The slower rival (the ring starves TensorE, +67) fell with that.
- **The last tile: +58.0 for +62.** A pair of matmuls grew by 52.3 ns ((65.4 - 47.0) / 352) for 53.3: the floor that would have made it 44 isn't there. VectorE took 56.0 us for the 57 worked out. The down stages grew by 3.3 each where 9.4 less 2 was taken. In down 0 TensorE's busy time grew by 6.1 us, at a granted clock of 1.00 where it had been 0.87 [rows 3], and its 3 us of idle time are gone. The mix grew by 8.3 us and not 4.
- **The projection of the last tile: +8.9 for +9.**
- **The moved chunk: the step that failed.** I priced a step at 0.26 to 0.29 us by comparing stages with 88 or 102 steps and stages with 45 or 52 [rows 3], and took +20 for 61, or 0.33 each. Stages compared like this differ in more than the number of steps: in which steps they hold, above all how many changes of ScalarE's table fall between Silus, and in the load of the tile after next. The price read clean is 0.17 to 0.23 us a step. And the chunk, ahead of the samples', pushed their Exp steps out of tile 4's up 0: 9 us back (275.3 to 266.6), which belong to no term of the change and can be had in the kernel before alone. Neither my terms nor my rivals had this. So of the 24 us 9 are this shift, 6 are the 17 steps that stand in the next row, and 9 are the price: the 44 steps here cost 4.8 us (266.6 to 271.4) and not 14.
- **Tile 4's layer-1 half and the states: +11.6 there and +4.0 in tile 5's O**, for +11 with 3.4 in the last tile. With the 17 steps that the +20 held for this half, 17 us were forecast for it. Some 5 are shown to be late weights, the reason given for the 11; 6.3 lie in up 1, for a cause that stays open.

The sum: -86.8 up to the layer-1 half of tile 0, for -98, and +74.2 behind it, for +102. A gain and a cost that were both too large cancel in part, so the total is nearer than its terms; of the three outcomes the one named, "within 2%", came, but as a gain of 0.4% and not a loss of 0.2%.

## What to carry to other kernels

When work is woven into another stream in fixed order, a change that adds work ahead shifts the phase of all that follows. List the build's order, look which costly steps (a function-table change, a wait on another queue) fall in which stage before and after, and cost them apart from the mean step. A price per step read from two stages holds only if these stages differ in nothing else; two kernels that differ only in the shares are the clean measurement. And where one engine both issues loads and computes in order, a shorter ring can show as late compute on that engine and not as a wait on weights.

## What the runs showed that I had not expected

- Write-backs from a ring of seven that is filled at DMA's full rate made 16 pieces take 72.9 us for 49.3 (GpSimd 30.0 us in waits for them), while in the joint stage, where two tiles share each piece, no engine waited for one of the same write-backs.
- A ring cut from ten slots to seven changed the total by -0.1% (-0.3 to +0.1).
- Twenty-four table loads of 1283 ns fewer, 31 us of ScalarE, and the kernel was 0.8% slower than the changed one (1.0042 against 0.9958): what grouping the steps delays outweighed the loads.
- Down 0 of the last tile: 256 columns at a granted clock of 0.87 took 26.5 us, 384 at 1.00 took 29.8.
